# Second layer's input modulated token-major and transposed by DMA, in a two-layer hybrid decoder trunk

**Profiler page.** One profiled execution on the slowest core, in us unless ns is written; L12 is line 12 of the kernel. 1 busy time (PEld: TensorE's weight loads), 2 busy tenths in 40 slices (PEclk: granted clock), 3 DMA queues, 4 the chain that ended last, 5 costly groups with the idle time before them and its releaser, 6 DMA issues.

```text
span 1175.0 us, 26775 instructions; the slowest of 8 cores (1165.4 to 1175.0 us)
## 1 busy us (share of the span) xinstructions
PE 1088.6 (93%) x7992; PEld 645.3 (55%) x7992; DVE 813.0 (69%) x1558; ACT 780.6 (66%) x1304; POOL 703.8 (60%) x615
## 2 busy tenths in 40 slices
PE   0477999999999999999999989999999999999995
PEld 0244666776767676676655545644444444444442
DVE  1146888888888888888856557256666666666777
ACT  2368888888888898888835465367676676652221
POOL 2138878888888788887838666113332322326876
PEclk9998999999999999999999999999999999999998
DMA  8956888777774783443465663026663524523443
GB/s 170 235 114 89 138 92 95 97 99 98 101 97 76 96 101 63 67 68 56 69 137 156 196 170 108 19 35 92 84 91 59 84 38 67 83 69 117 166 157 126
DMA packets 139581, 119.74 MB, mean 102 GB/s; under 512 B 108976, under 2 KB 109360, under 8 KB 138032
## 3 DMA queue, kind: packets, MB, share of 16 engines
q0 software_dynamic: 23760, 55.68, 33.6%
q1 hardware_dynamic: 115680, 62.34, 23.2%
HBM read 123.33 MB, written 16.78 MB: 119 GB/s over the span
## 4 chain that ended last, share of the span: by engine, by line
PE 71%; DMA 7%; ACT 7%; DVE 6%; issue 5%; POOL 3%; DVEq 0%; ACTq 0%; SPq 0%; POOLq 0%
PE pair L787 11%; PE pair L644 10%; PE bank L890 10%; PE bank L847 9%; PE pair L615 9%; PE pair L628 8%; DMA sb_oT<-xT 4%; ACT L1062 3%; DVE sb_arena L1315 3%; PE pair L906 3%; PE pair L919 3%; DMA sb_arena<-x 2%; PE bank L687 2%; DMA sb_arena<-sb_arena 1%; PE pair L876 1%
## 5 line engine op out<-in xcount | busy, mean ns | idle before, releaser
L644 PE MATMUL pair<-sb_arena,sb_hT 128*128 128x256 bf16 x2048 | 236.5, 274 | 2.1 <-ACT sb_arena L1047 2.1
L644 PEld LDWEIGHTS pair<-sb_arena,sb_hT 128*128 128x128 bf16 x2048 | 199.8, 98 | 33.1 <-issue 4.2
L396 POOL TENSOR_TENSOR sb_arena<-sb_arena,sb_den 128x512 f32<-128x512 f32 x64 | 66.3, 1036 | 232.4 <-DVE sb_den L1459 232.4
L787 PE MATMUL pair<-sb_arena,sb_oT 128*128 128x512 bf16 x904 | 198.5, 380 | 0.0
L787 PEld LDWEIGHTS pair<-sb_arena,sb_oT 128*128 128x128 bf16 x904 | 88.7, 98 | 104.6 <-issue 1.4
L1248 DVE TENSOR_TENSOR_SCAN sb_arena<-sb_smask,sb_arena 128x512 f32<-128x512 f32 x64 | 124.8, 1950 | 27.3 <-DMA sb_smask<-smask 10.9
L615 PE MATMUL pair<-sb_hT,sb_arena 128*128 128x512 bf16 x512 | 125.1, 388 | 10.0 <-DVE sb_hT L1230 6.3
L1437 DVE TENSOR_TENSOR sb_arena<-sb_arena 128x1024 bf16<-128x1024 bf16 x124 | 91.5, 738 | 59.8 <-ACT sb_arena L1176 59.8
L1176 ACT ACTIVATE sb_arena<-pair 128x1024 bf16<-128x1024 f32 x124 | 120.4, 1021 | 11.4 <-PE pair L906 11.4
L628 PE MATMUL pair<-sb_hT,sb_arena 128*128 128x512 bf16 x512 | 123.2, 384 | 4.8 <-DVE sb_arena L1258 4.8
L381 POOL TENSOR_TENSOR sb_arena<-sb_arena 128x1024 f32<-128x1024 f32 x31 | 85.3, 2751 | 69.2 <-ACT sb_arena L1143 69.1
(11 more groups left out here) (128 smaller groups left out, 1925.7 us busy)
## 6 DMA issues: line engine op xcount, KB each, us to landing
out<-sb_arena SPq DMA_DIRECT2D x31, 512.0 KB, 2.9
sb_arena<-hg_w_vz POOLq DMA_DIRECT2D x32, 256.0 KB, 4.6
sb_oT<-ada_w POOLq DMA_DIRECT2D x32, 256.0 KB, 5.4
sb_arena<-x SPq DMA_DIRECT2D x16, 512.0 KB, 7.3
sb_arena<-out SPq DMA_DIRECT2D x16, 512.0 KB, 4.2
sb_oT<-xT POOLq DMA_DIRECT2D x3, 2048.0 KB, 23.4
sb_arena<-sw_w_in POOLq DMA_DIRECT2D x24, 256.0 KB, 4.7
sb_oT<-ada_w POOLq DMA_DIRECT2D x4, 1024.0 KB, 23.6
```

What stands on the lines that cost most here:

```text
L644: mm = pe.matmul(pair23[:, t * 256:(t + 1) * 256], hT[:, dc, (4 * i + t) * 128:(4 * i + t + 1) * 128], wVZ[h % 2][:, dc, :], start=(dc == ...
L787: mm = pe.matmul(banks[(tt % 2) * 2 + nb], oT[:, e, tt * 128:(tt + 1) * 128], w[:, nb * 512:(nb + 1) * 512], start=(e == 0), stop=(e == 15))
```

**Timings so far.**

- Time before: 1177.78 us, median of 2 runs (1176.44 to 1179.11)
- Profiled execution: 1176.04 us, span of its slowest core 1175.0 us
- Spans of the eight cores: 1165.4 to 1175.0 us
- TensorE busy: 1088.6 us, 93% of the span
- VectorE / ScalarE / GpSimd busy: 813.0 / 780.6 / 703.8 us
- TensorE idle in 660 to 680, 680 to 700, 700 to 720 us: 0.00, 3.12, 0.00 us
- GpSimd busy in 720 to 740, 800 to 820 us: 14.28, 6.37 us of 20
- Share of DMA in 660 to 680, 800 to 820, 960 to 980 us: 0.80, 0.63, 0.16

**Computes.**

```python
for layer in range(2):
    mod = silu(c) @ ada_w[layer] + ada_b[layer]
    shift, scale, gate = split(mod, 3)
    h = x * (1 + scale) + shift
    if layer == 0:
        y = hgrn2_mixer(h, ...)   # gated linear recurrence, 16 heads of 128
    else:
        y = swa_mixer(h, ...)     # window 128, 32 query heads, 4 key/value heads of 64, sinks, ALiBi
    x = layer_norm(alpha * x + (1 + gate) * y, ln_g[layer], ln_b[layer])   # alpha = 4**0.25
```

**Modification.** The seam no longer applies ln_g and ln_b to make x1. ScalarE's normalised tile n is stored as it is, and GpSimd makes h = n * g' + b' from it in one multiply and one add (`pool_h`), with g' = ln_g * (1 + scale) and b' = ln_b * (1 + scale) + shift. The bf16 tile is transposed by two DMAs of 128 x 512 into `hT`, so `pe_tp` and `act_tp` go. x1 = n * ln_g + ln_b is made during attention: SP loads n from `out`, GpSimd multiplies (odd V) and adds (even V) in V = 5 to 37, and SP stores x1. The gates' blocks of `ada_w` use the one-column products of `pe_mod` instead of eight of 512 columns; g', b' and the two gate rows are formed in columns, transposed once, written to four rows of `out` and read back broadcast. Loads of the second layer's first weights are split in four, and two blocks of `sw_w_out` are loaded later.

```diff
-        cbc = sb("cbc", [128, 8, 128], BF16)
+        hb0 = sb("hb0", [128, D], BF16)
+        modv = sb("modv", [128, 4, 8])
+        tH = f32v(93, 1024)
+        modr = hb0[0:32, 0:256].bitcast(F32)
+        hb = [hb0[:, :], smask[:, :].bitcast(BF16)]
+        x1s = [f32v(77, 1024), f32v(81, 1024), g1p[0][:, :]]
+        x1g, x1b = f32v(53, 1024), f32v(57, 1024)
...
+        def pool_h(tt):
+            pool.wait_ge(nrm_ok, tt + 1)
+            if tt == 0:
+                pool.wait_ge(ld_ln, 32)
+            if tt >= 1:
+                pool.wait_ge(hb_ok, 2 * tt)
+            pool.tensor_tensor(tH, xin[0][tt % 4], lnp_g[0], ALU.mult).then_inc(ga_ok, 1)
+            pool.wait_ge(ga_ok, tt + 1)
+            if tt >= 2:
+                pool.wait_ge(h_in[tt % 2], 32 * (tt // 2))
+            for half in range(2):
+                hsl = slice(half * 512, half * 512 + 512)
+                pool.tensor_tensor(hb[tt % 2][:, hsl], tH[:, hsl], lnp_b[0][:, hsl], ALU.add).then_inc(hb_ok, 1)
+        def pool_norm0():
+            for tt in range(16):
+                pool_h(tt)
+                if 1 <= tt < 5:
+                    pool_w_sw4(wkv, ld_kv, 4, tt - 1)
+                if 5 <= tt < 9:
+                    pool_w_sw4(wq1[0], ld_q1[0], 0, tt - 5)
+                if 9 <= tt < 13:
+                    pool_w_sw4(wz1[0], ld_z1[0], 5, tt - 9)
...
+        def pool_x1(V):
+            if 5 <= V < 37 and V % 2 == 1:
+                k = (V - 5) // 2
+                pool.wait_ge(ld_n[k % 3], 16 * (k // 3 + 1))
+                if k == 0:
+                    pool.wait_ge(ld_ln, 64)
+                pool.tensor_tensor(x1s[k % 3], x1s[k % 3], x1g, ALU.mult).then_inc(xg_ok, 1)
+            if 6 <= V < 38 and V % 2 == 0:
+                k = (V - 6) // 2
+                pool.wait_ge(xg_ok, k + 1)
+                pool.tensor_tensor(x1s[k % 3], x1s[k % 3], x1b, ALU.add).then_inc(x1_ok, 1)
         def pool_mixer1():
             for V in range(64):
                 pool_w(V)
+                pool_x1(V)
...
             for tt in range(16):
-                sp.wait_ge(y_ok, tt + 1)
+                sp.wait_ge(nrm_ok, tt + 1)
                 sp.dma_start(out=out_d[tt * 128:(tt + 1) * 128, :], in_=xin[0][tt % 4]).then_inc(st_x1[tt % 4], 16)
                 if tt >= 1 and tt + 3 < 16:
                     n = tt + 3
-                    sp.wait_ge(tp_ps, tt)
+                    sp.wait_ge(ga_ok, tt)
                     sp.wait_ge(st_x1[(tt - 1) % 4], 16 * ((tt - 1) // 4 + 1))
                     sp.dma_start(out=xin[0][n % 4], in_=x_d[n * 128:(n + 1) * 128, :]).then_inc(ld_x[n % 4], 16)
+                for half in range(2):
+                    sp.wait_ge(hb_ok, 2 * tt + half + 1)
+                    sp.dma_start(out=hT[:, half * 4:half * 4 + 4, tt * 128:(tt + 1) * 128], in_=hb[tt % 2][:, half * 512:half * 512 + 512],
+                                 transpose=True).then_inc(h_in[tt % 2], 16)
...
             for V in range(64):
                 sp_oT1(V)
+                if 7 <= V < 39 and V % 2 == 1:
+                    k = (V - 7) // 2
+                    sp.wait_ge(x1_ok, k + 1)
+                    sp.dma_start(out=out_d[k * 128:(k + 1) * 128, :], in_=x1s[k % 3]).then_inc(st_x1[k % 3], 16)
+                if 2 <= V < 34 and V % 2 == 0:
+                    k = (V - 2) // 2
+                    if k >= 3:
+                        sp.wait_ge(st_x1[k % 3], 64 + 16 * (k // 3))
+                    sp.dma_start(out=x1s[k % 3], in_=out_d[k * 128:(k + 1) * 128, :]).then_inc(ld_n[k % 3], 16)
...
         def pe_late_ada(j):
             pe.wait_ge(ld_ada1[j % 4], 64 * (j // 4 + 1))
-            w = ada1[j % 4]
-            if 2 <= j < 6:
-                mm = pe_mod(w, banks[7])
-            else:
-                for dc in range(8):
-                    mm = pe.matmul(banks[7], cbc[:, dc, :], w[:, dc, :], start=(dc == 0), stop=(dc == 7))
-            mm.then_inc(ada_ps, 1)
+            pe_mod(ada1[j % 4], banks[7]).then_inc(ada_ps, 1)
...
         def pe_k(m, G, tb):
             pe_kv_free(m)
-            pe.wait_ge(h1_ok, 32 * (tb + 1))
+            pe_h(4 * tb + 2)
+            pe_h(4 * tb + 3)
...
             for tt in range(16):
                 pe_out(0, tt)
-                if 3 <= tt < 11:
-                    pe_tp(tt - 3)
-                if 10 <= tt < 15:
-                    pe_tp(tt - 2)
-            pe_tp(13)
-            for m in range(4):
-                pe_k(m, m % 2, m // 2)
-            pe_tp(14)
-            for m in range(4, 6):
+            for m in range(6):
                 pe_k(m, m % 2, m // 2)
             pe_v(6, 0)
-            pe_tp(15)
             for p in range(1, 6):
                 pe_v(6 + p, p)
...
             for tt in range(16):
-                if 3 <= tt < 11:
-                    act_tp(tt - 3)
-                if 10 <= tt < 15:
-                    act_tp(tt - 2)
                 act_norm(0, tt)
                 if tt >= 8:
                     act_M(0, tt - 8)
-            act_tp(13)
-            act_tp(14)
-            act_tp(15)
```

More of the change, by code:

```diff
@@ L36, in build_program @@
     adaw_d = din("ada_w", [12, 128, 4096])
-    adab_d = din("ada_b", [2, 3 * D])
-    adabT_d = din("ada_bT", [128, 32])
+    adabT_d = din("ada_bT", [128, 48])
+    lnT_d = din("ln_T", [128, 16])
     lng_d = din("ln_g", [2, D])
@@ L76, in build_program @@
         cactb = sb("cactb", [128, 8], BF16)
-        cbc = sb("cbc", [128, 8, 128], BF16)
-        adabT = sb("adabT", [128, 2, 2, 8])
+        hb0 = sb("hb0", [128, D], BF16)
+        adabT = sb("adabT", [128, 2, 3, 8])
+        lnT = sb("lnT", [128, 2, 8])
+        modv = sb("modv", [128, 4, 8])
+        modt = sb("modt", [128, 8])
         lbl = sb("lbl", [128, 16, 2])
@@ L87, in build_program @@
         g1p = [sb(f"g1p{L}", [128, D]) for L in range(2)]
-        modfm = [sb(f"modfm{L}", [128, 2, 8]) for L in range(2)]
+        modfm = [sb("modfm0", [128, 2, 8])]
         stC = sb("stC", [128, 2, 6])
@@ L161, in build_program @@
         cact_ok, oml_ok, esink_ok, esink2_ok = sem("cact_ok"), sem("oml_ok"), sem("esink_ok"), sem("esink2_ok")
-        set_ok, cbc_ok, ldiff_ok, lbm1_ok = sem("set_ok"), sem("cbc_ok"), sem("ldiff_ok"), sem("lbm1_ok")
+        set_ok, cb_ok, ldiff_ok, lbm1_ok = sem("set_ok"), sem("cb_ok"), sem("ldiff_ok"), sem("lbm1_ok")
         mod_ps, mod_ok, ada_ps, ada_ok = sem("mod_ps"), sem("mod_ok"), sem("ada_ps"), sem("ada_ok")
@@ L178, in build_program @@
             sem("lv_ok"), sem("rstd_ok"), sem("nmr_ok"), sem("nrm_ok"), sem("lg_ok"), sem("y_ok"))
-        tp_ps, h1_ok = sem("tp_ps"), sem("h1_ok")
+        mb_ok, mg_ok, mt_ps, mr_ok, st_mod = sem("mb_ok"), sem("mg_ok"), sem("mt_ps"), sem("mr_ok"), sem("st_mod")
+        ga_ok, hb_ok, h_in = sem("ga_ok"), sem("hb_ok"), [sem(f"h_in{i}") for i in range(2)]
+        ld_n, xg_ok, x1_ok = [sem(f"ld_n{i}") for i in range(3)], sem("xg_ok"), sem("x1_ok")
         kv_ps, kv_ok = sem("kv_ps"), sem("kv_ok")
@@ L290, in pool_wo1 @@
             pool.dma_start(out=wo1[j][:, k, :], in_=swwo_d[j][:, k * 1024:(k + 1) * 1024]).then_inc(ld_wo1[j], 16)
-        def pool_w_sw(view, s, n):
-            pool.dma_start(out=view, in_=swwi_d[n].rearrange("p (c n) -> p c n", n=512)).then_inc(s, 16)
         def pool_w_sw4(view, s, n, k):
@@ L372, in pool_lead_in @@
             pool_gd(2, 0)
[L374 to L378, removed]
-                if tt == 0:
[L380 to L389, removed]
+        def pool_h(tt):
[11 more added lines that the diff above has]
+                pool.tensor_tensor(hb[tt % 2][:, hsl], tH[:, hsl], lnp_b[0][:, hsl], ALU.add).then_inc(hb_ok, 1)
@@ new lines, in pool_norm0, with pool_norm1 @@
+        def pool_norm0():
[7 more added lines that the diff above has]
+                    pool_w_sw4(wz1[0], ld_z1[0], 5, tt - 9)
+        def pool_norm1():
+            for tt in range(15):
+                xa = xin[1][tt % 4]
+                pool.wait_ge(nrm_ok, 17 + tt)
+                if tt == 0:
+                    pool.wait_ge(ld_ln, 96)
+                pool.tensor_tensor(xa, xa, lnp_g[1], ALU.mult).then_inc(lg_ok, 1)
+                pool.wait_ge(lg_ok, tt + 1)
+                pool.tensor_tensor(xa, xa, lnp_b[1], ALU.add).then_inc(y_ok, 1)
@@ L407, in pool_mixer1 @@
                     pool_w_sw4(wz1[1], ld_z1[1], 6, V - 5)
[L408 to L411, removed]
                 if 13 <= V <= 16:
@@ L419, in pool_mixer1 @@
                     pool_w_sw4(wz1[0], ld_z1[0], 7, V - 17)
-                if 21 <= V <= 24:
-                    pool_wo1(3, V - 21)
                 if 28 <= V <= 31:
@@ L429, in pool_mixer1 @@
                     pool_w_sw4(wz1[1], ld_z1[1], 8, V - 33)
+                if 37 <= V <= 40:
+                    if V == 37:
+                        pool.wait_ge(kv_ps, 16)
+                        pool.wait_ge(x1_ok, 16)
+                    pool_wo1(0, V - 37)
+                if 41 <= V <= 44:
+                    if V == 41:
```

(111 more changed lines are left out.)

**Effect.** The kernel now needs 0.58% more time.

| | before | after |
|---|---|---|
| Median | 1177.63 us (10 runs) | 1183.79 us (11 runs) |
| Ratio after/before | | 1.0058, 95% interval 1.0044 to 1.0071 |
| Profiled execution's spans | 1165.4 to 1175.0 us | 1176.2 to 1180.5 us |
| Core 1: first gate product of attention (`pe_z1`) starts | 765.7 us | 743.7 us |
| Core 1: from there to the start of the last one | 286.5 us | 313.9 us |

The kernel is 0.6% slower. On core 1, the slowest in both profiled executions, attention starts 22.0 us earlier and lasts 27.4 us longer: -22.0 + 27.4 + 0.1 = +5.5 us, the difference of the two spans.

What follows compares the result with a forecast made beforehand. TensorE was taken to set the pace at the seam. Savings of 14, about 5 and 0 to 2 us made 19 to 21 us; less 2 us for new waits, minus 18 us: 1160 us, range 1151 to 1177 us.

Steps and rivals of the forecast that it cites:

- Transposes off TensorE, 14 us, and the wait with its slow stretch, 5 us: At the seam, removing 16 transpose batches of 0.87 us saves 14 us; the 3.1 us wait and slow products, about 5 more.
- One-column products for the gates, 0 to 2 us: In the first layer, the gates' one-column products replace wide ones, taking 0 to 2 us less.
- The longer path of h by GpSimd and DMA transposes is hidden: At the seam, tile 15 needs 17 us after its projection, while keys, values and first queries cover about 27 us.
- GpSimd's pass of 2.66 us just fits into its 3.00 us of idle time per block, so it costs little (2 us): In 32 attention blocks, a pass fits GpSimd's idle time; 2 us taken off for new waits here and at the seam.
- TensorE waits for GpSimd's own product (gate times reciprocal denominators) only if it comes more than about a microsecond late: In attention, TensorE tolerates GpSimd's product coming up to about a microsecond late; part of the 2 us for new waits.
- The rival named, loads and stores of x1 crowding the DMA queues: In attention, late loads hold back GpSimd's product and TensorE: 1.5 us per block, 48 us, 1207 us; over 2% slower: 0.06.

**Why the prediction missed.**

The prediction was a gain of 18 us, to 1160 us (1151 to 1177 us). The kernel became 6 us slower, 1183.79 us.

**The main cause.** In 32 of the 64 attention blocks GpSimd now makes a pass of 128 x 1024 fp32 that reads SBUF. VectorE's mask product (the exponentiated scores times the mask, 128 x 1024 bf16), which has both inputs in SBUF, does not run beside it: it ends only 0.55 us after the pass has ended, and its mean doubled from 733 to 1464 ns. A block went from 4.59 us, set by TensorE, to about 5.45 us, set by a loop of VectorE and GpSimd; attention became 27.4 us longer. Without the passes (and so without ln_g and ln_b in the second residual) the changed kernel took 1155.16 us, 28.6 us less. With the passes alone added, the old kernel took 1204.71 us, 2.4% more, and its attention 28.4 us more. Both differences are close to the 27.4 us in question.

The Trainium skill, "SBUF — State Buffer", section "Who interferes with whom", says that a VectorE instruction with two SBUF inputs contends with a GpSimd instruction that reads SBUF and not with one that only writes it; its section "SBUF: two separate sides" adds that whichever of the two starts first gets the port pair that they share for the whole instruction. The traces agree: 1464 ns beside passes that read, 750 ns beside 2.42 us per block of memsets that only write, and 0.69 us for a VectorE product with one input in PSUM, begun inside a pass. A memset has no arithmetic either; that reading is what counts rests on the page, as no run has a GpSimd instruction that computes without reading SBUF.

**Step by step.**

- *Transposes off TensorE, 14 us, and the wait with its slow stretch, 5 us: right.* From the full groups of the out-projection to attention's first gate product core 1 took 160.2 us before (605.5 to 765.7) and 141.7 us after (602.0 to 743.7): 18.5 us less against 19 forecast. The slow product group of 7.92 us went with a mean granted clock of 0.91 in 680 to 700 us, where TensorE had waited 3.1 us; after the change the clock there was 1.00.
- *One-column products for the gates, 0 to 2 us: too low.* A block of 32 one-column products keeps TensorE 0.80 us (it starts at 150.59, the next work at 151.39), a block of eight wide ones 1.73 us (152.91 to 154.64); for four blocks 3.7 us, and the out-projection's full groups start 3.5 us earlier.
- *The longer path of h by GpSimd and DMA transposes is hidden: right.* TensorE was idle 0.31 us in the stretch from 600 to 740 us, although the DMA engines' busy share stood at 0.91 to 1.18 from 620 to 700 us and a transpose took 5.3 to 5.7 us to land.
- *GpSimd's pass of 2.66 us just fits into its 3.00 us of idle time per block, so it costs little (2 us): this step failed.* The size of the pass was on the safe side (2.35 to 2.51 us on average in attention), and GpSimd's time did suffice: 2.42 us per block of memsets in the same place cost nothing (ratio 0.9993, 0.9982 to 1.0003). What the step left out is that the pass takes VectorE's time as well; none of the rows that it rests on shows a VectorE instruction. VectorE had only some 1.5 us per block to spare before, two waits of 0.57 and 0.96 us, and the term of 2 us for new waits should have been 27 us.
- *TensorE waits for GpSimd's own product (gate times reciprocal denominators) only if it comes more than about a microsecond late: not the wait that came.* What TensorE waited for was VectorE's gate step, which empties the bank of TensorE's gate product and comes right behind the held mask product: 26.0 us over 32 blocks. GpSimd's product, itself held by some 0.4 us per block (1.03 to 1.45 us), did cost: it lies in the same loop, and VectorE waited 1.07 us for it in each block.
- *The rival named, loads and stores of x1 crowding the DMA queues: wrong.* Without them, with the passes kept, the kernel took 1182.28 us, no better than with them. With them and without the passes TensorE was never idle in a stretch in which the DMA share was 0.99. The size named for a paced attention, 48 us at 1.5 us per block, was also above the 0.86 us per block that came.

**How large the loss is depends on the pass's own length.** In the old kernel a pass that multiplies one tile with itself also brought the mask product to 1505 ns, yet blocks took 5.02 us and the loss was only 14.4 us. By itself that pass takes 1.88 us, where the change's pass, with two different tiles, takes 2.35 us: 0.47 us less, against blocks that are 0.43 us shorter. Only what the loop takes beyond TensorE's 4.59 us is lost, so 0.43 us per block halved the loss. The order changed as well: there GpSimd's own product mostly started ahead of the first mask product and kept its 1.03 us, and the pass behind it was held to 2.33 us; with the change's pass it is mostly the product that is held (1.33 to 1.58 us) and not the pass. Either way GpSimd is held once per block, by some 0.4 us. In the one block where the short pass ran in the order of the changed kernel, the block took 4.88 us, so the order is not what made it cheap. Twice in the stretch a block has one mask product instead of two, and GpSimd is not held: there it took 4.57 and 4.58 us with the short pass and 5.03 us twice in the changed kernel, again the difference of the passes.

**What to carry to other kernels.**

In these runs idle time of GpSimd was free for memsets, which do not read SBUF, and a VectorE product with an input in PSUM ran undisturbed inside a pass (0.69 us); a pass that reads SBUF beside VectorE's product of two SBUF tensors was not free. Before moving a pass there, list VectorE's instructions in the same stretch with their operands, and add the pass's length to VectorE's timeline wherever such an instruction has both inputs in SBUF and falls into it. Look for such pairs in the trace of the old kernel: there a mask product of 0.68 us took 1.08 us when it started inside GpSimd's own product. A gain at a seam should also be set against what the moved work costs per iteration of the loop that takes it in: 22 us won once were lost as 0.86 us in each of 32 blocks.

**What the runs showed of the hardware.**

- The exclusion works both ways: VectorE's mask product was held by a GpSimd pass (0.68 to 2.09 us), GpSimd's product by a mask product that had started first (1.03 to 1.42 us), and a GpSimd pass likewise (2.35 to 2.79 us, and 1.88 to 2.33 us for one tile times itself). The held instruction shows as busy, not as waiting, so the waits alone do not name the cause.
- A GpSimd multiply of 128 x 1024 fp32 took 1.88 us when both inputs were the same tile and 2.35 us with two different tiles, neither held.
- A GpSimd memset of 128 x 1024 fp32 took 0.95 us beside a running VectorE and left the mask product at 735 to 750 ns.
- The Trainium skill, "SBUF — State Buffer", section "SBUF: two separate sides", says that DMA and compute engines do not contend for SBUF. The runs agree: VectorE's mask product had a mean of 737 ns in 800 to 940 us, where all x1 transfers ran without the passes and the DMA share was 0.47 to 0.99, and 733 ns in the kernel before, where it was 0.43 to 0.71.
